# The causal mask of mLSTM and SSD as a third product in the spread row's PSUM bank

### Which function is being tuned?

```python
# mLSTM, 4 heads, both directions
dlog = jnp.where(_causal(t), bt[..., :, None] - bt[..., None, :] + it[..., None, :], -jnp.inf)
s = jnp.exp(dlog - m_t[..., None]) * jnp.einsum('bnthk,bnshk->bnhts', q, k)
...
# SSD, 8 heads, both directions
seg = jnp.where(_causal(t), at[..., :, None] - at[..., None, :], -jnp.inf)
y = jnp.einsum('bnhts,bnshp->bnthp', jnp.exp(seg) * cb, xdt)
```

### What does the change do?

The mask, copied once to a rounded tile `neg_r` (its value is now -2^100, a power of two), is added in the bank by a third matmul: a rounded identity as weights, the mask broadcast over the three blocks as the moving operand. VectorE's addition, the tiles `pt` and their semaphore go. ScalarE reads the bank itself, and the next spread into that bank waits for ScalarE's exponentials. To make room, `mean_w` shrinks to one column that is broadcast. VectorE makes the two rounded copies once, at the start.

```diff
-NEG = -1e30
+NEG = -2.0 ** 100
...
+        neg_r = at("neg_r", [P, 2, P], neg_at, F32R)[0]
+        ident_r = sb("ident_r", [P, P], F32R)
...
             def spread(r, rr, bank, read):
                 if read > 0:
-                    pe.wait_ge(pr_x, read + passed(pr_x))
+                    pe.wait_ge(pr_e, read + passed(pr_e))
                 row = picked[:, rr // 32, rr % 32:rr % 32 + 1].to_broadcast([P, P])
                 mm(ps[bank][:, 0:T], row, x5_hi[:, :], start=True, stop=False)
-                mm(ps[bank][:, 0:T], row, x5_lo[:, :], start=False, stop=True).then_inc(pr_bc, 1)
+                mm(ps[bank][:, 0:T], row, x5_lo[:, :], start=False, stop=False)
+                mm(ps[bank][:, 0:T].rearrange("p (a b) -> p a b", b=P), ident_r[:, :],
+                   neg_r[:, r % 2:r % 2 + 1, :].to_broadcast([P, NT, P]), start=False, stop=True).then_inc(pr_bc, 1)
...
             def pair(r, rr):
-                act.wait_ge(pr_x, r + 1 + passed(pr_x))
+                act.wait_ge(pr_bc, r + 1 + passed(pr_bc))
...
-                    last = af(pr[r % 3][:, c], pt[r % 2][:, c], ACT.Exp, bias=t_1[:, t, rr:rr + 1])
+                    last = af(pr[r % 3][:, c], ps[2 if r < 8 else DECAY_BANKS[r % 2]][:, c], ACT.Exp,
+                              bias=t_1[:, t, rr:rr + 1])
...
+            cp(neg_r[:, :, :], neg[:, :, :])
+            cp(ident_r[:, :], ident[:, :])
...
-            def exps(r, d):
-                dve.wait_ge(pr_bc, r + 1 + passed(pr_bc))
-                if r >= 2:
-                    dve.wait_ge(pr_e, r - 1 + passed(pr_e))
-                tt(pt[r % 2][:, :].rearrange("p (a b) -> p a b", b=P),
-                   neg[:, d:d + 1, :].to_broadcast([P, NT, P]),
-                   ps[2 if r < 8 else DECAY_BANKS[r % 2]][:, 0:T].rearrange("p (a b) -> p a b", b=P), ALU.add).then_inc(pr_x, 1)
...
                 for r in range(8):
                     scores(r, ps[3], r // 2 + 1)
-                    if r < 6:
-                        exps(r + 2, r % 2)
                     weights(r)
```

More of the change, by code:

```diff
@@ L171 @@
          "ml_kw": 8, "nm_ms": 3, "nm_out": 9, "nm_sd": 3, "nm_sq": 9, "nm_tr": 9, "nm_y": 9, "post": 24, "pr_bc": 24,
-         "pr_e": 24, "pr_n": 24, "pr_qk": 6, "pr_s": 24, "pr_x": 24, "resid": 24, "row_a": 6, "row_d": 4, "row_p": 1,
+         "pr_e": 24, "pr_n": 24, "pr_qk": 6, "pr_s": 24, "resid": 24, "row_a": 6, "row_d": 4, "row_p": 1,
          "sd_o": 8, "sd_p": 8, "sd_w": 10, "sd_y": 3, "st_loaded": 48, "tr_act": 13, "tr_pe": 13}
@@ L201, in build @@
         ident = sb("ident", [P, P])
-        mean_w = sb("mean_w", [P, P])
+        mean_w = sb("mean_w", [P, 1])
+        neg_at = end["at"]
         neg = sb("neg", [P, 2, P])
+        neg_r = at("neg_r", [P, 2, P], neg_at, F32R)[0]
+        ident_r = sb("ident_r", [P, P], F32R)
         hmask = sb("hmask", [P, 2, len(LEVELS), P // 2], U8)
@@ L273, in build @@
         so = [qa[:, d, :, 0:P] for d in range(2)]
-        (y_ml, gates_b, pt0, pt1, pr0, pr1, pr2, st0, st1, co0, co1), es = region(
+        (y_ml, gates_b, _, pr0, pr1, pr2, st0, st1, co0, co1), es = region(
             mix0, ("y_ml", [P, NH, T]), ("gates_b", [P, GB, T]),
-            *[(n, [P, T]) for n in ("pt0", "pt1", "pr0", "pr1", "pr2", "st0", "st1")], ("co0", [P, C1]),
+            ("spare", [P, T]), *[(n, [P, T]) for n in ("pr0", "pr1", "pr2", "st0", "st1")], ("co0", [P, C1]),
             ("co1", [P, C1]))
@@ L285, in build @@
             ("ho1", [P, 4, SP_]))
-        pt, pr, st, kw, co = (pt0, pt1), (pr0, pr1, pr2), (st0, st1), (kw0, kw1), (co0, co1)
+        pr, st, kw, co = (pr0, pr1, pr2), (st0, st1), (kw0, kw1), (co0, co1)
         (cbuf0, cbuf1), e6 = region(mz0, ("cbuf0", [P, T]), ("cbuf1", [P, T]))
@@ L413, in build @@
         pr_bc = signal("pe", "pr_bc")
-        pr_x = signal("dve", "pr_x")
         pr_e = signal("act", "pr_e")
@@ L983, in rows @@
                 pe.wait_ge(tr_act, 3 + passed(tr_act))
-                mm(ps[0][:, 0:P], mean_w[:, :], dlast[:, :], start=True, stop=True).then_inc(row_p, 1)
+                mm(ps[0][:, 0:P], mean_w[:, :].to_broadcast([P, P]), dlast[:, :], start=True, stop=True).then_inc(row_p, 1)
                 pe.wait_ge(tr_act, 4 + passed(tr_act))
@@ L2225, in heads @@
                     last.then_inc(ml_h, 1)
-                exps(0, 0)
-                exps(1, 1)
                 for r in range(8):
                     scores(r, ps[3], r // 2 + 1)
-                    if r < 6:
-                        exps(r + 2, r % 2)
                     weights(r)
@@ L2301, in ssd @@
                 for d, t in ((0, 2), (1, 1)):
-                    if d:
-                        exps(8, 0)
                     step(read_out(d, t, zth[:, :], 7 + d))
@@ L2316, in skipped @@
                         step(tt(yx[:, t - 1, :], yx[:, t - 1, :], dst[:, :], ALU.add))
-                exps(9, 1)
                 for r in range(16):
                     scores(8 + r, ps[2], 5 + r // 8, 64 + 32 * (r % 2) + r // 2)
-                    if r < 14:
-                        exps(10 + r, r % 2)
                     if r in (2, 5, 8):
@@ L2423, in constants @@
     pos = np.concatenate([np.sin(ar), np.cos(ar), np.sin(ac), np.cos(ac)], -1).astype(np.float32)
-    return {"ident": np.eye(P, dtype=np.float32), "mean_w": np.full((P, P), 1.0 / D, np.float32), "neg": neg,
+    return {"ident": np.eye(P, dtype=np.float32), "mean_w": np.full((P, 1), 1.0 / D, np.float32), "neg": neg,
             "hmask": hm, "sgn": sgn, "pos": pos.T.reshape(KC, P, NL_TOK)
```

### What does the profiler show before the change?

How to read it: one execution, slowest core, us unless ns; L and a number is a source line. 1 busy time by engine, 2 the same in 40 slices (tenths; PEclk the granted TensorE clock), 3 DMA queues, 4 the chain that set the end, 5 groups by cost and what they waited for, 6 DMA issues and landing times.

```text
span 2280.8 us, 32352 instructions
## 1 busy us (share of the span) xinstructions
PE 2154.3 (94%) x12346; PEld 2060.3 (90%) x12346; DVE 1378.4 (60%) x2133; ACT 902.7 (40%) x1376; POOL 1178.3 (52%) x500
## 2 busy tenths in 40 slices
PE   4999998999999998999999999899998999999997
PEld 1899998879989998999989999897898899899997
DVE  4488776765565575786147779694747447554422
ACT  4423227332544526332263222644344462533222
POOL 5555556533343555655556555564424346475552
PEclk8899999999999999999999999999999999999998
DMA  7455674422333334665445668543322333344432
GB/s 283 139 196 196 217 243 138 128 76 83 95 94 97 102 120 139 199 198 158 127 139 185 203 200 273 169 134 94 92 85 84 110 93 111 103 151 125 127 119 69
DMA packets 95730, 324.68 MB, mean 142 GB/s; under 512 B 11120, under 2 KB 17392, under 8 KB 95088
## 3 DMA queue, kind: packets, MB, share of 16 engines
q1 hardware_dynamic: 88272, 313.06, 43.2%
q10 hardware_dynamic: 7328, 9.83, 1.3%
HBM read 318.65 MB, written 4.20 MB: 142 GB/s over the span
## 4 chain that ended last, share of the span: by engine, by line
PE 81%; DVE 8%; ACT 5%; issue 3%; POOL 1%; DMA 1%; SPq 0%; DVEq 0%; ACTq 0%; POOLq 0%
PE ps L716 21%; PE ps L718 21%; PE ps L717 21%; PE ps L866 2%; PE ps L867 2%; PE ps L868 2%; PE ps L917 2%; ACT x L1304 1%; ACT whi L1228 1%; PE ps L1152 1%; PE ps L1153 1%; PE ps L1154 1%; POOL wlo L683 1%; PE ps L1129 1%; ACT ht L1271 1%
## 5 line engine op out<-in xcount | busy, mean ns | idle before, releaser
L683 POOL TENSOR_TENSOR wlo<-raw,whi 128x1024 fp32r<-128x1024 f32 (+2 forms) x496 | 1178.0, 2385 | 1064.5 <-ACT whi L1228 1040.8
L1228 ACT CAST whi<-raw 128x1024 fp32r<-128x1024 f32 (+1 forms) x496 | 511.9, 1037 | 844.4 <-DMA raw<-in_w_f 423.9
L716 PE MATMUL ps<-h_hi,whi 128*128 128x384 f32 x2176 | 736.3, 338 | 13.7 <-DVE vb L1833 5.5
L718 PE MATMUL ps<-h_hi,wlo 128*128 128x384 f32 x2176 | 730.1, 336 | 0.0
L717 PE MATMUL ps<-h_lo,whi 128*128 128x384 f32 x2176 | 730.0, 335 | 0.0
L716 PEld LDWEIGHTS ps<-h_hi,whi 128*128 128x128 f32 x2176 | 410.8, 189 | 20.9 <-POOL wlo L683 8.6
L717 PEld LDWEIGHTS ps<-h_lo,whi 128*128 128x128 f32 x2176 | 410.8, 189 | 1.0 <-issue 1.0
L718 PEld LDWEIGHTS ps<-h_hi,wlo 128*128 128x128 f32 x2176 | 410.5, 189 | 0.0
L1812 DVE SCALAR_TENSOR_TENSOR mprod<-mrow,ps 128x1024 f32<-128x1024 f32 x208 | 253.3, 1218 | 7.4
L716 PE MATMUL ps<-act_hi,whi 128*128 128x384 f32 x704 | 235.8, 335 | 3.6 <-DVE vb L1833 3.6
L718 PE MATMUL ps<-act_hi,wlo 128*128 128x384 f32 x704 | 235.2, 334 | 0.0
(11 more groups left out here) (303 smaller groups left out, 2659.6 us busy)
## 6 DMA issues: line engine op xcount, KB each, us to landing
raw<-in_w_f SPq DMA_DIRECT2D x192, 512.0 KB, 3.6
raw<-in_w_in SPq DMA_DIRECT2D x152, 512.0 KB, 3.6
mrow<-in_w_row SPq DMA_DIRECT2D x104, 512.0 KB, 4.5
raw<-in_w_down SPq DMA_DIRECT2D x64, 512.0 KB, 3.6
raw<-in_w_down SPq DMA_DIRECT2D x32, 384.0 KB, 3.3
raw<-in_w_branch SPq DMA_DIRECT2D x24, 512.0 KB, 3.5
raw<-in_w_mod SPq DMA_DIRECT2D x16, 512.0 KB, 5.6
raw<-in_w_out SPq DMA_DIRECT2D x16, 512.0 KB, 3.6
```

The source lines that it names most:

```text
L683: nc.gpsimd.tensor_tensor(wlo[s][:, 0:w], raw[s][:, 0:w], whi[s][:, 0:w].bitcast(F32), ALU.subtract).then_inc(w_split, 1)
L716: mm(out, hi_, xh[:, xc, :], start=start and n == 0, stop=False)
L718: last = mm(out, lo_, xh[:, xc, :], start=False, stop=stop and n == len(chunks) - 1)
L1228: act.copy(whi[s][:, 0:w], raw[s][:, 0:w]).then_inc(w_hi, 1)
```

### How fast was the old version?

| | before |
|---|---|
| median of 3 runs | 2288.08 us (2284.51 to 2289.41) |
| the profiled execution | 2282.55 us, span 2280.8 us |
| PE busy | 2154.3 us (94%) |
| DVE busy | 1378.4 us (60%) |
| ACT busy | 902.7 us (40%) |
| POOL busy | 1178.3 us (52%) |
| granted TensorE clock, mean | 0.981 |
| chain that ended last | PE 81%, DVE 8%, ACT 5%, issue 3% |

### Did it help?

The kernel now needs 0.65% more time.

| | before | after |
|---|---|---|
| median | 2286.66 us (4 runs, 2284.51 to 2289.41) | 2302.43 us (4 runs, 2299.21 to 2304.13) |
| ratio, 95% interval | | 1.0065 [1.005, 1.008] |
| the profiled execution | 2282.55 us, span 2280.8 | 2299.21 us, span 2297.4 |

A forecast was written before the change was run, and what follows sets the result against it. The prediction took TensorE to bound SSD, and TensorE alternating with a chain through VectorE and ScalarE to bound mLSTM. Its terms, 8.3 + 3.5 - 5.0, gave about +7 us, stated as +6: 2294 us, range 2285 to 2301.

The forecast's parts named there:

- TensorE bounds SSD, each added matmul costs its pitch: In SSD TensorE is never idle, so each added matmul adds its pitch; 48 x 0.173 = 8.3 us, both stages.
- VectorE's 32 additions saved in SSD: In SSD, 32 of the 48 removed VectorE additions of 0.55 us were taken to be off the path.
- The bank comes free later, which delays mLSTM's start by 1.8 us a layer: At mLSTM's start the second and third spreads must each wait for ScalarE's exponentials: 1.8 us a layer, 3.5 in all.
- ScalarE runs ahead in mLSTM's tail and gives back 2.5 us a layer: In mLSTM's tail, with the mask in the bank, ScalarE no longer waits for the addition: 2.5 us a layer, 5 in all.
- The strongest way to the other side: mLSTM's tail waits vanish with their clock drop, some 6 us a layer, and its start costs nothing: about 2283 us.

### Why was the prediction wrong?

The direction was right (slower), the size was not: 2294 us was forecast, at most 2301, and 2302.43 measured, 15.8 us more than before. The main cause is 48 added products on TensorE's path, which were sized right (8.8 us when they were added alone), and a gain of 5 us in mLSTM's tail that did not come, because VectorE's operations there wait for GpSimd's, and TensorE waits for VectorE's. Place by place, over both layers, with the forecast's 8.3 us of products put where the products stand: SSD was to be 5.5 us longer and became 5.6 longer; the first 16 us of mLSTM were to be 4.9 longer (3.5 of waits, 1.4 of products) and became 5.5 longer; the rest of mLSTM was to be 3.6 shorter (a gain of 5.0 less 1.4 of products) and became 2.0 longer; the rest of the kernel was to stay and became 2.7 longer. That forecast adds up to 6.8 us, and the tail makes 5.6 of the 9.0 us that it lacks.

- *TensorE bounds SSD, each added matmul costs its pitch.* Right. 32 products of 0.173 us are 5.5 us, and SSD became 2.78 and 2.82 us longer in the two layers. With all 48 products added to the kernel before and VectorE's additions kept, the kernel took 2295.87 us, +8.8, where the prediction had 8.3; that it came so near is in part luck, for only 6.2 of the 8.8 us lie in mLSTM and SSD. VectorE's 32 additions saved in SSD were worth nothing, as forecast: SSD took 91.91 and 91.87 us with them and 91.92 without.

- *The bank comes free later, which delays mLSTM's start by 1.8 us a layer.* About right in place and size: the third spread starts 4.30 us after the first instead of 2.67, two waits of 1.01 and 1.07 us for ScalarE's exponentials stand before the second and third spread, and in the first layer some 1.3 us more go to nine matmuls that follow at 0.32 us instead of 0.173, at the lower clock. The first 16 us are 3.5 and 2.0 us longer, 1.4 of both being products. As a term by itself it is not shown: with the third spread moved behind a weight unit this wait went, a wait for the convolution took its place, and the kernel took 2303.05 us, no less than the changed one.

- *ScalarE runs ahead in mLSTM's tail and gives back 2.5 us a layer.* The failed step. That ScalarE runs ahead is true: VectorE's wait for its result fell from 2.56 to 0.45 us, and TensorE's wait of 2.18 us behind it is gone. But the prediction took these waits as time to be had, with the rest of the chain left as it was. Behind the exponentials ScalarE casts the next weight unit, and GpSimd's subtraction of 2.4 us starts as soon as the cast is done. Run ahead by ScalarE, it falls on VectorE's operations instead of on VectorE's wait: three that took 0.88 us take 2.98, and TensorE waits 2.00 us behind them, one step earlier than before, with a fall of its clock behind that. Past its first 16 us mLSTM became 0.8 and 1.2 us longer, not 2.5 shorter.

- *That this is the cause* is shown by cutting GpSimd's subtractions into four pieces each, with the same work. The changed kernel then took 2292.52 us instead of 2302.43, and the kernel before, cut the same way, 2283.40 instead of 2287.58. They are 9.1 us apart, not 15.8; by the spread of the runs the two figures are only just parted, but the stages in the traces show where the difference lies. In that pair mLSTM past its first 16 us is 2.8 and 2.5 us shorter by the change: about the 5 us of the prediction, once GpSimd's long operations are out of the way. In the first layer half of this is clock: the mean granted clock of the stretch is 1.00 in the changed kernel with the pieces and 0.98 in the other. In the second it is 1.00 in both, and there TensorE's waits for the carried state are 3.6 us instead of 5.4. That it comes so near the forecast is in part luck.

- VectorE's long operations end where GpSimd's end: the one on `hout` that started within the GpSimd operation of 633.32 to 635.72 ended at 635.87, and with pieces of at most 0.8 us the longest of its kind fell from 2.49 to 0.84 us. The mask addition that the change removed, which had one operand in PSUM, never took more than 0.555 us in 48 times. The page "SBUF — State Buffer" of the Trainium skill, section "Who interferes with whom", says that a VectorE operation with two inputs in SBUF and a GpSimd operation that reads SBUF exclude each other, and that the later one waits until the first has ended; the trace agrees for the operations on `hout`, which read two tiles in SBUF. Operations on one tile and a scalar per partition (`kw<-mkt,pr`) were held up too, the longest took 2.43 us instead of 0.27. So what the change took out of VectorE's list is work that GpSimd did not hold up.

- *The strongest way to the other side*, tail waits gone with their clock drop, did not come about: TensorE waited 5.9 us for the carried state in the first mLSTM after the change, 4.9 before. Only with GpSimd's subtractions in pieces did the clock in the tail of the changed kernel stay at its upper level, and 3.6 us of waits were left even then.

What stays open: mLSTM and SSD account for 13.1 of the 15.8 us in the two traces. The other 2.7 us lie elsewhere and are not located. Single executions of the unchanged kernel ranged from 2281.39 to 2297.45 us in one series, and in the traces stages with the same code differ by 1.5 to 2 us where the granted clock fell for a moment (the second mLSTM took 90.45 us before and 88.64 in the kernel with the change in SSD alone), so this can be chance. It need not be: in all seven kernels that have the rounded copies and the small `mean_w`, the median grew by 1.8 to 5.2 us more than the two stages of the trace, and in the one without them, the kernel before with GpSimd's subtractions in pieces, by 0.5 us less. A cost of the copies or of the moved tiles outside the two stages was not tested.

### What carries over to other kernels?

Before a wait is booked as a gain, ask what else starts earlier with the engine that no longer waits: here the cast behind the exponentials, and with it a GpSimd operation that held up operations of VectorE by up to 2.2 us. Where VectorE is on the path and GpSimd is not, short GpSimd operations can cost little and bound the wait: here four pieces for one took 2.9 us instead of 2.4 on an engine that was half idle, and the changed kernel took 9.9 us less. Work moved from an engine with slack to one that is never idle cost its whole pitch in SSD (2.8 us a layer), however small its share.

### What did the runs show of the hardware?

An operation of VectorE on 128x3 elements took 2.30 us where the same one takes 0.16, for it started within a GpSimd operation (637.92 to 640.30 us) and ended 0.02 us behind it. At mLSTM's start the same two waits of TensorE for ScalarE were followed by a fall of the granted clock in the first layer (0.72 from 584.5 to 590.5 us) and not in the second (1.00 from 1696 to 1702 us), where the stage's start was 1.5 us less delayed. It did not go by the layer: with the change in mLSTM alone the clock fell at the start of the second layer's stage and not of the first's. And where it had fallen at the start, it fell less in the tail: of six stages with the change in mLSTM and GpSimd's operations whole (in two of them the third spread was moved), the two with the fall took 73.4 us past their first 16 us, at a granted clock of 0.98, and the four without it 75.5 us, at 0.93. A third product of 384 columns with an identity as weights followed its neighbours at the usual 0.17 to 0.18 us. ScalarE's three exponentials of one matrix took 0.88 us from PSUM and 0.99 from SBUF.
